# Neighbourhood attention with queries on the partitions and a row maximum, issued between the merge-logit matmuls

### Which function is being tuned?

```python
def hybrid_layer(x, ...):
    h = rms_norm(x, norm_g)
    z = h @ w_in                                   # 1024 -> 10240 columns
    a_val, qkv, c_in, d_in, br_gates, merge_logits = jnp.split(z, IN_SPLITS, axis=-1)
    y_a = fourier_mixer(a_val)                     # 2-D DFT per group
    y_b = neighborhood_attention(q, k, v, rpb)     # softmax(q k / 8 + bias, in the window) v
    y_c = conv_module(c_in, ...)                   # GLU, 31-tap depthwise conv, LayerNorm, swish
    y_d = spatial_gating(d_in, ...)                # LayerNorm, 128x128 mixing, gate
    ys = jnp.stack([y_a, y_b, y_c, y_d], axis=2) * jax.nn.silu(br_gates)
    proj = jnp.einsum('btnw,nwd->btnd', ys, w_branch)
    return x + jnp.sum(jax.nn.sigmoid(merge_logits) * proj, axis=2) @ w_out
```

### What was edited?

- The order of the chunks is 4 to 8, 10, 11 in phase 2; q, k, v and the attention's gate (chunks 1, 2, 3, 9) move to phase 3, where the convolution and the gating are now issued between their 128 groups.
- Phase 4 is the 256 groups of the merge logits with 128 attention steps between them, from the 13th group on. hT stays in SBUF through it.
- A step takes a pair of heads and a tile of 128 queries (8 rows by 16 columns) against 16 rows by 32 columns of keys (12 rows at the upper and lower edge), with the queries on the partitions. Its parts are staggered over four steps.
- The row maximum is taken on the vector engine, the exponential sums its row, GpSimd scales the probabilities by the reciprocal, and PE transposes them for the value matmuls.
- The bias is a host-built table, six times 1280 columns per pair of heads, loaded in three parts; the factor 1/8 goes into q, which is stored in tile order.
- The values are loaded in windows, 16 transfers per quarter. Of the merge weights, `wbr` is loaded in phase 4 at the 81st group, and `wo` after its end.

```diff
-    CHUNKS = [("copy", 1), ("copy", 2), ("tm", 3), ("glu", 4), ("copy", 6), ("tmln", 7), ("gateA", 8),
-              ("gate", 9), ("gate", 10), ("gate", 11)]
+    CHUNKS = [("glu", 4), ("copy", 6), ("tmln", 7), ("gateA", 8), ("gate", 10), ("gate", 11)]
+    ORDER = [0, 4, 5, 6, 7, 8, 10, 11, 1, 2, 3, 9] + [12 + c for c in range(8)]
...
     MIX = []
-    for n in range(256):
-        MIX.append("logits")
-        if n % 3 == 2 and n // 3 < 40:
-            MIX.append("conv")
-        elif n % 3 == 2 and 44 <= n // 3 < 78:
-            MIX.append("gating")
+    for n in range(128):
+        MIX.append("proj")
+        if n < 60 and n % 3 != 2:
+            MIX.append("conv")
+        elif n >= 66 and (n - 66) * 35 // 62 != (n - 65) * 35 // 62:
+            MIX.append("gating")
+
+    MIX2 = []
+    for n in range(256):
+        MIX2.append("logits")
+        if n >= 12 and (n - 12) * 128 // 240 != (n - 11) * 128 // 240:
+            MIX2.append("attention")
+    MIX2 += ["attention"] * 3
...
+                def attention():
+                    for s in range(131):
+                        if s < 128:
...
+                            for h in range(2):
+                                hs = slice(64 * h, 64 * h + 64)
+                                b = bank(("qk", l, s, h), 4 + h)
+                                e.matmul(PS[b][:, 0:nk], lhsT=qv[hs, j % 2, c], rhs=kv[hs, 4 * kg[0]:4 * kg[-1] + 4,
+                                         KEY_COL[c]:KEY_COL[c] + 32], start=True, stop=False)
...
+                            for h in range(2):
+                                e.matmul(PS[4 + h][:, 0:nk], lhsT=ident, rhs=tab[:, 3 * h + KIND[c], at0:at0 + nk], start=False,
+                                         stop=True).then_inc(S["scores"], tick("scores", (l, s, h)))
+                        if 2 <= s < 130:
...
+                            e.wait_ge(S["probs_normed"], at("probs_normed", (l, u, 1)))
+                            b = bank(("pt", l, u), 6)
+                            for h in range(2):
+                                for k in range(len(key_groups(j))):
+                                    ins = e.transpose(out=PSB[b][:, (4 * h + k) * 128:(4 * h + k + 1) * 128],
+                                                      in_=Ps[u % 3][h][:, k * 128:(k + 1) * 128], identity=ident)
+                            ins.then_inc(S["probs_turned"], tick("probs_turned", (l, u)))
+                        if s >= 3:
...
+                            for k in range(len(kg)):
+                                for h in range(2):
+                                    hs = slice(64 * h, 64 * h + 64)
+                                    ins = e.matmul(PS[7][hs, c * 128:(c + 1) * 128], lhsT=vw[:, kg[k], c, hs],
+                                                   rhs=PTs[u % 2][:, (4 * h + k) * 128:(4 * h + k + 1) * 128],
+                                                   start=(k == 0), stop=(k == len(kg) - 1))
...
+                                e.activation(out=Ps[s % 3][h][:, 0:nk], in_=PS[book.bank(("qk", l, s, h))][:, 0:nk], func=AF.Exp,
+                                             bias=negmax[s % 2][:, h:h + 1], accum_out=sums[s % 2][:, h:h + 1]).then_inc(
+                                    S["probs"], frees("probs", (l, s, h), ("qk", l, s, h)))
...
+                                e.tensor_reduce(out=negmax[s % 2][:, h:h + 1], in_=PS[book.bank(("qk", l, s, h))][:, 0:nk],
+                                                axis=mybir.AxisListType.X, op=ALU.max, negate=True).then_inc(
+                                    S["row_maximum"], tick("row_maximum", (l, s, h)))
...
+                            e.reciprocal(out=recs[u % 2], in_=sums[u % 2]).then_inc(S["sums_inverted"], tick("sums_inverted", (l, u)))
...
+                            e.tensor_copy(out=PTs[u % 2].rearrange("p (h k) -> p h k", h=2)[:, :, 0:nk],
+                                          in_=PSB[6].rearrange("p (h k) -> p h k", h=2)[:, :, 0:nk]).then_inc(
+                                S["probs_ready"], frees("probs_ready", (l, u), ("pt", l, u)))
...
+                                e.tensor_scalar(out=Ps[u % 3][h][:, 0:nk], in0=Ps[u % 3][h][:, 0:nk], scalar1=recs[u % 2][:, h:h + 1],
+                                                scalar2=None, op0=ALU.mult).then_inc(
+                                    S["probs_normed"], tick("probs_normed", (l, u, h)))
...
+                phase_end(P0 + 4)
+
                 e.dma_start(out=wo, in_=wout_in.ap()[l].rearrange("(j p) d -> p j d", p=128)).then_inc(
                     S["merge_weights_loaded"], 16)
-                phase_end(P0 + 4)
-
                 if l == L - 1:
```

More of the change, by code:

```diff
@@ L62, in attn_tables @@
 def attn_tables(rpb):
[L63 to L72, removed]
+    out = np.empty((L, 8, 128, 3, 1280), np.float32)
+    qr, qw = np.arange(128) // 16, np.arange(128) % 16
+    for kind, (q0, k0) in enumerate(((0, 0), (16, 8), (48, 32))):
+        qc = (q0 + qw)[:, None]
+        start_c = np.clip(qc - 8, 0, 48)
+        for at, r0, k_row0, nrow in ((0, 24, 20, 16), (512, 0, 0, 12), (896, 56, 52, 12)):
+            kr = (k_row0 + np.arange(nrow * 32) // 32)[None, :]
+            kc = (k0 + np.arange(nrow * 32) % 32)[None, :]
+            r = (r0 + qr)[:, None]
+            start_r = np.clip(r - 4, 0, 56)
+            inside = (kr >= start_r) & (kr < start_r + 8) & (kc >= start_c) & (kc < start_c + 16)
+            dr = np.clip(kr - r + 7, 0, 14)
+            dc = np.clip(kc - qc + 15, 0, 30)
+            out[:, :, :, kind, at:at + nrow * 32] = np.where(inside, rpb[:, :, dr, dc], np.float32(-30000.0))
+    out = out.reshape(L, 4, 2, 128, 3, 1280).transpose(0, 1, 3, 2, 4, 5)
+    return np.ascontiguousarray(out).reshape(L, 4, 128, 6, 1280)
 class Book:
@@ L271, in write, with by_tile, key_groups, table_part @@
     ones6 = A6.bf(128)
+    mixs = [A6.f32(512) for _ in range(2)]
     assert A6.off <= NBF - 22112 + 2 * 16 * XW + 4096
[L275 to L288, removed]
-    assert A4.off <= TOPW, A4.off
+    A4 = Arena(AT0)
+    kT = A4.bf(T)
+    vw = A4.bf(16 * 4 * 128).rearrange("p (r c d) -> p r c d", r=16, c=4)
+    qr = [A4.bf(1024) for _ in range(2)]
+    gr = [A4.bf(1024) for _ in range(2)]
+    assert A4.off <= AT0 + 4 * T
+    A4 = Arena(SH + 2 * T)
+    tab = A4.bf(6 * 1280).rearrange("p (k n) -> p k n", k=6)
+    Ps = [[A4.bf(512) for _ in range(2)] for _ in range(3)]
+    PTs = [A4.bf(1024) for _ in range(2)]
+    negmax = [A4.f32(2) for _ in range(2)]
+    sums = [A4.f32(2) for _ in range(2)]
+    recs = [A4.f32(2) for _ in range(2)]
+    assert A4.off <= TOPW, A4.off
+    TILES = [(hp, j, c) for hp in range(4) for j in range(8) for c in range(4)]
+    KEY_COL = (0, 8, 24, 32)
+    KIND = (0, 1, 1, 2)
+    def by_tile(out, src):
+        return (out.rearrange("p (c r w) -> p r c w", c=4, r=8), src.rearrange("p (r c w) -> p r c w", c=4, r=8))
+    def key_groups(j):
+        return range(max(2 * j - 1, 0), min(2 * j + 3, 16))
+    def table_part(j):
+        return (1, 512) if j == 0 else (2, 896) if j == 7 else (0, 0)
     A7 = Arena(BASE)
@@ L463, in _, with proj @@
                 phase_end(P0 + 2)
-                def logits():
-                    for n in range(256):
[L467 to L472, removed]
+                def proj():
+                    for idx in (1, 2, 3, 9):
+                        wn = "weights_loaded%d" % (POS[idx] % 2)
+                        e.wait_ge(S[wn], at(wn, (l, idx)))
+                        for n in range(32):
+                            if idx == 3:
+                                b = bank(("z", l, idx, 0, n), of=4)
+                                for k in range(8):
+                                    ins = e.matmul(PS[b], lhsT=hT[:, k, n * 128:(n + 1) * 128], rhs=wbuf[POS[idx] % 2][:, k, :],
+                                                   start=(k == 0), stop=(k == 7))
+                                ins.then_inc(S["projected"], tick("projected", (l, idx, 0, n)))
+                            else:
+                                zgroup(l, idx, n // 8, n % 8, 4)
+                            yield
                 def conv():
@@ L521, in _ @@
                 turn[0] = 0
-                parts = {"logits": logits(), "conv": conv(), "gating": gating()}
+                parts = {"proj": proj(), "conv": conv(), "gating": gating()}
                 for part in MIX:
@@ L563, in _ @@
+                turn[0] = 0
+                parts = {"logits": logits(), "attention": attention()}
+                for part in MIX2:
+                    next(parts[part], None)
                 phase_end(P0 + 4)
@@ L732, in conv @@
                             yield
[L734 removed]
+                parts = {"proj": proj(), "conv": conv()}
                 for part in MIX:
@@ new lines, in logits @@
+                def logits():
+                    for n in range(256):
+                        idx, g, blk = 12 + n // 32, n % 32 // 8, n % 8
```

(154 more changed lines are left out.)

463 lines of the change are left out of this document (217 added, 246 removed).

### Where does the old version spend its time?

One profiled execution on the slowest core, in us unless ns is written; L12 is line 12 of the kernel. 1 busy time (PEld: TensorE's weight loads), 2 busy tenths in 40 slices (PEclk: granted clock), 3 DMA queues, 4 the chain that ended last, 5 costly groups with the idle time before them and its releaser, 6 DMA issues.

```text
span 4477.8 us, 68583 instructions; the slowest of 8 cores (4448.7 to 4477.8 us)
## 1 busy us (share of the span) xinstructions
PE 3927.0 (88%) x23488; PEld 1996.0 (45%) x23488; DVE 1871.1 (42%) x2828; ACT 1778.2 (40%) x3118; POOL 435.6 (10%) x426
## 2 busy tenths in 40 slices
PE   4798999989999699699668899999899996977886
PEld 2493444434444366244237644444344444643332
DVE  5452126432323222577565312363133223227776
ACT  2351121325643388343334312123366335853333
POOL 1000002002312110000010000110132112000000
PEclk8668999999999899899876699999999998988988
DMA  5003223436656424677420131335475544545552
GB/s 142 35 2 86 76 66 95 113 106 155 149 165 190 145 69 97 221 232 240 144 94 2 39 99 43 100 89 137 105 176 159 164 138 133 131 128 183 188 183 85
DMA packets 319069, 549.10 MB, mean 123 GB/s; under 512 B 25616, under 2 KB 263568, under 8 KB 297872
## 3 DMA queue, kind: packets, MB, share of 16 engines
q1 hardware_dynamic: 225744, 415.73, 29.1%
q0 software_dynamic: 50496, 61.87, 8.8%
q10 hardware_dynamic: 42496, 67.12, 4.4%
HBM read 389.40 MB, written 209.78 MB: 134 GB/s over the span
## 4 chain that ended last, share of the span: by engine, by line
PE 74%; DVE 8%; DMA 8%; issue 4%; SPq 2%; ACT 2%; POOLq 1%; POOL 0%; ACTq 0%; DVEq 0%
PE ps L384 45%; PE ps L448 5%; DMA sb<-x 4%; PE ps L586 3%; PE ps L559 3%; PE ps L497 3%; PE ps L545 3%; PE ps L546 2%; PE ps L561 2%; DVE sb L1091 2%; PE ps L428 2%; PE ps L427 2%; SPq L1445 1%; DVE sb L841 1%; DMA sb<-w_in 1%
## 5 line engine op out<-in xcount | busy, mean ns | idle before, releaser
L384 PE MATMUL ps<-sb 128*128 128x512 bf16 x9216 | 2050.8, 384 | 78.1 <-DMA sb<-w_in 50.3
L384 PEld LDWEIGHTS ps<-sb 128*128 128x128 bf16 x9216 | 901.9, 99 | 1185.6 <-issue 172.0
L586 PE MATMUL ps<-sb 128*128 128x512 bf16 x2048 | 496.0, 406 | 169.3 <-DVE sb L1071 80.0
L698 ACT ACTIVATE sb<-ps 128x512 bf16<-128x512 f32 x512 | 298.6, 596 | 489.6 <-PE ps L384 489.4
L810 ACT ACTIVATE sb<-ps 128x512 bf16<-128x512 f32 x512 | 290.1, 609 | 362.5 <-PE ps L586 209.5
L586 PEld LDWEIGHTS ps<-sb 128*128 128x128 bf16 x2048 | 207.6, 103 | 455.1 <-issue 247.5
L682 ACT ACTIVATE sb<-ps 128x512 bf16<-128x512 f32 x320 | 191.1, 597 | 469.3 <-PE ps L384 450.7
L754 ACT ACTIVATE sb<-ps 128x448 bf16<-128x448 f32 (+7 forms) x904 | 334.7, 412 | 89.9 <-PE ps L546 60.9
L1091 DVE SCALAR_TENSOR_TENSOR sb<-sb 128x512 bf16<-128x512 bf16 x512 | 319.1, 686 | 101.6 <-DMA sb<-final_g_bc 83.4
L545 PE MATMUL ps<-sb 128*128 128x448 bf16 (+7 forms) x904 | 260.7, 289 | 69.5 <-DMA sb<-vtok 34.1
L933 DVE SCALAR_TENSOR_TENSOR sb<-sb,ps 128x512 bf16<-128x512 bf16 x256 | 175.3, 688 | 229.6 <-ACT sb L682 210.8
(11 more groups left out here) (102 smaller groups left out, 3912.0 us busy)
## 6 DMA issues: line engine op xcount, KB each, us to landing
sb<-x SPq DMA_DIRECT2D x128, 512.0 KB, 5.3
thm<-sb SPq DMA_DIRECT2D x64, 1024.0 KB, 4.6
sb<-thm SPq DMA_DIRECT2D x64, 1024.0 KB, 11.1
sb<-w_in POOLq DMA_DIRECT2D x40, 1024.0 KB, 12.6
sb<-hc SPq DMA_DIRECT2D x64, 540.0 KB, 11.2
sb<-ys ACTq DMA_DIRECT2D x32, 1024.0 KB, 9.0
gu<-sb SPq DMA_DIRECT2D x24, 1024.0 KB, 3.8
ys<-sb SPq DMA_DIRECT2D x16, 1024.0 KB, 4.2
```

The costliest lines, as they stand in the source:

```text
L384: ins = e.matmul(PS[b], lhsT=wbuf[idx % 2][:, k, g * 128:(g + 1) * 128], rhs=hT[:, k, bs512(blk)], start=(k == 0), stop=(k == 7))
L586: ins = e.matmul(PS[b], lhsT=wbr[:, n * 4 + kc, dg * 128:(dg + 1) * 128], rhs=ysb[:, n * 4 + kc, :], start=(kc == 0), stop=(kc == 3))
L698: e.activation(out=stage[sb_][:, bs512(blk)], in_=PS[book.bank(key)], func=AF.Tanh, scale=0.5).then_inc(S["stage_by_act"], frees("stage_by ...
```

### What were the times without the change?

| quantity | value |
|---|---|
| median of 3 runs | 4482.48 us (4476.15 to 4531.3) |
| the profiled execution's own time | 4479.45 us |
| its span, slowest core | 4477.8 us |
| spans of the 8 cores | 4448.7 to 4477.8 us |
| granted TensorE clock, mean by core | 0.912 to 0.917 |
| busy share PE, DVE, ACT, POOL | 88%, 42%, 40%, 10% |
| chain that ended last: PE, of which L384 | 74%, 45% |

### What did the forecast say?

The prediction took the matrix engine to bound every stretch touched: 280 us removed, less 187 of new attention and 45 of losses, saves 48 us a layer, 96 in all, giving 4390 us, range 4290 to 4510.

### Did it help?

The kernel now needs 2.1% more time.

The changed kernel is slower: the ratio of its time to that of the kernel before is 1.0214, 95% interval 1.0133 to 1.0296. The median of its five runs is 4731.23 us (4574.75 to 4945.25) against 4483.16 us; that median contains executions in which one or both dies ran at a lower clock, and the ratio leaves such executions out on both sides, so 4575 to 4593 us is the time to think of.

What follows compares the result with a forecast made beforehand.

Steps and rivals of the forecast that it cites:

- The likeliest case: Whole kernel: faster than the kernel before by over 2%, chance 0.49.
- the range: Whole kernel: a time of 4290 to 4510 us around the predicted 4390 us.
- The slow side: Attention steps: a five-engine chain pacing them at 6 us loses about 130 us more a layer, 4640 us; slower by over 2%: 0.16.
- drained tail: Per layer: an estimated loss of 15 us, counted against the saved matrix work.
- output weights: Start of the merge, where these weights are now loaded: an estimated loss of 15 us a layer.
- The other engines should keep up: Attention steps: about 4.8 us each for the other engines, enough for ScalarE's work and two GpSimd scalings under 0.9 us each.
- the chain that was the rival: Attention step: maximum, exponential, reciprocal, scaling, transpose across five engines; at 6 us a step, 4640 us; slower by over 2%: 0.16.
- 15 us of waits in the convolution: Convolution: an estimated loss of 15 us a layer, its blocks following each other in 18 us where they had 28.
- 1.33 to 1.78 us a step, say 187 us a layer: New attention: matrix work of 120 full steps, 160 to 214 us a layer, taken as 187.
- Both pairs that were in doubt: Attention step: score matmuls 0.44 us, or 0.22 side by side; value matmuls 0.45, or 0.22 if two run together.
- the lower bound of the forecast, 1.33: Attention step: the low end of its matrix work, 1.33 us of a range up to 1.78.
- 280 us: Old attention with its front: 280 us per layer that the change removes.

### Why was the prediction wrong?

The forecast was 4390 us, 48 us a layer saved; the kernel got slower by 2.1%, 30 to 39 us a layer in the phases that the change touches. The likeliest case and the range both missed. The slow side had been given to a chain within a step (maximum, exponential, reciprocal, scaling, transpose) that paces every step at 6 us. That is not what happened: full steps run at TensorE's pace, 5.21 us, and the chain is too slow only in one step of eight.

**Main cause.** TensorE, which the forecast took to be busy throughout, waits. In layer 1 it stands idle for 28 to 37 us, by core, in the phase with the convolution and the gating, where the kernel before had 0 to 5, and for 32 to 44 us in the phase of the logits and the attention. With the waits of the attention's phase removed the ratio to the kernel before was 1.0031 instead of 1.0218, and with one more projection chunk in the convolution's phase as well 0.9935. So two sets of waits, which TensorE need not have, turn a gain of 0.65% into a loss of 2%. The new attention, as it stands, gains nothing: with the rearranged projections kept and the old attention put back behind the logits, the kernel took 1.0196 of the time before (1.0165 to 1.0228).

Term by term, in us for layer 1, medians of the eight cores (a gain is positive):

| term | forecast | measured |
|---|---|---|
| old attention and its front, gone | 280 | 268 |
| new attention, without waits | -187 | -219 |
| waits in its phase | 0 | -37 |
| pause ahead of the merge (drained tail 15, output weights 15) | -30 | -13 |
| convolution and gating packed into half the groups | -15 | -30 |
| one more phase change | 0 | -6 |
| sum | 48 | -37 |

The sum comes near the 39 us by which the phases got longer. The sizes come from the runs: 219 is the phase without waits, 662 us, less 443 for the logits, and 37 is what it took longer with them (699).

**"The other engines should keep up", with two scalings on GpSimd "under 0.9 us each".** This is the step that failed: the sum held no wait at all in the attention's phase, and there were 37 us. One part is GpSimd. The bound came from a 2048-wide product of two tensors (3.6 us, a quarter of it per 512 columns). The scaling by a per-partition scalar takes 1562 ns for 128x512, from the groups by form in that phase:

```profile
L1310 POOL TENSOR_SCALAR sb<-sb 128x512 bf16<-128x512 bf16 x192 | 297.7, 1562 | 193.1 <-DVE sb L1125 193.0
```

Two of them are 3.1 us, and ahead of them, in VectorE's order, stand the next step's two row maxima of 0.69 and the reciprocal of 0.16: 4.7 us in all. That fits into a step with two logit groups, 5.2 us, but not into every eighth step, which has one and lasts 3.5: 16 waits of up to 1.4 us, each in such a step, 18.6 us a layer. So the chain that was the rival did cost time, in 16 of the 128 steps. The other part is a queue, which no term of the sum held: 64 value transfers ahead of the first logit stores cost 24.8 us in layer 1 on the slowest core, 12.7 to 20.9 on the others. Spreading the transfers and giving half the scalings to VectorE shortened the phase by 39 us a layer.

**"15 us of waits in the convolution."** Mis-sized: 30 us net. The phase is some 40 us longer than its matmuls, and the phase that the chunks left got rid of 9 to 12 us of waiting for weights. The forecast had the convolution's blocks follow each other in 18 us instead of 28. In the traces it was 21.6 instead of 30.2, but 19.9 of the 21.6 are matmuls: the wait is 1.6 to 1.9 us a block, 9.9 us in all. ScalarE takes its work in order, and the copy that the next mean matmul needs stands behind a table load and a logarithm that wait for VectorE's variance. Most of the idle time lies elsewhere, in the starts and tails of convolution and gating, such as 5.5 us before the first taps. With one more chunk to fill the time, the waits for the mean matmul went and the two projection phases together lost 12 to 15 us a layer. Another order on ScalarE was not tried. VectorE's normalisation product (128x512 in float32) has a mean of 1430 ns in the packed phase and had 688 before; it stayed at 1323 with the additional chunk, when the waits were gone, so it does not explain them by itself, and why it is slower stays open.

**"1.33 to 1.78 us a step, say 187 us a layer."** The range held for a full step, but at its upper end, and the layer's 219 us lie just above the 160 to 214. A full step, by the timeline of the changed kernel:

```profile
1240.41 3.63 PE L392 MATMUL ps<-sb 128*128 128x512 bf16 x16
1243.97 0.39 PE L567 MATMUL ps<-sb 64*128 64x512 bf16 x2
1244.29 0.61 PE L574 MATMUL ps<-sb 128*128 128x512 bf16 x2
1244.73 0.61 PE L583 MATMUL ps<-sb 128*128 128x128 bf16 x8
1245.28 0.41 PE L599 MATMUL ps<-sb 128*64 128x128 bf16 x8
1245.62 3.63 PE L392 MATMUL ps<-sb 128*128 128x512 bf16 x16
```

From one run of logits to the next it is 5.21 us, of which 16 x 0.216 are the logits: 1.75 us for the step. Both pairs that were in doubt do run side by side: the two half-row score matmuls take one pass. But each change of the array's shape goes with 0.09 to 0.12 us: 16 logit matmuls last 3.46 us and the score matmuls start after 3.56; a pass of 512 columns is 0.216 us and the bias starts after 0.32; and likewise before and after the value matmuls. Four changes a step are some 0.4 us, near 50 us a layer: the lower bound of the forecast, 1.33, plus a term that it lacked. Widening the value matmuls to the whole array, which takes two changes away and streams 0.22 us more in a full step, left the phase as long as it was (700.6 against 702.6 us).

**"280 us" of old attention and front.** They went, but the stretch that gave the 246 us of attention ends at 1801 us, 12 us after its last matmul at 1788.6 on that core. From first to last matmul it is 235 us (median), so 268 with the front.

**What held, and what came cheaper.** The matmuls of logits and projections kept their pace. Drained tail and output weights were forecast at 30 us; the pause ahead of the merge grew by 13 (27.4 to 40.4 us). With the old attention put back, where the output weights load earlier, it was 26.6, but what the weights and what the tail have of the 13 was not run apart.

### What carries over to other kernels?

When work is moved to fill an engine's idle time, cost the place that it leaves, too: here the convolution had hidden behind twice as many matmuls. For every engine in a new chain take the duration of the very instruction from a trace or bound it upwards, and put the longest engine's step against the shortest period of the schedule, not the mean one. Look at what stands ahead of the first store or the first result in each in-order queue when a phase begins.

### What did the runs show of the hardware?

- Where the matmuls change between the full array and half of it, the next one starts about 0.1 us late, for half the rows (3.56 us instead of 3.46) and for half the columns (0.149 instead of 0.056) alike. For the columns a run shows it: with full-width value matmuls the delay ahead of them went. The Trainium skill, "TensorEngine Tiling (Array Packing)", section Key Properties, says that changing the tiling mode drains the engine; the trace agrees that such a change takes time, and gives the price. Eight half-width matmuls of 128 columns gained no more than the two changes around them cost (700.6 against 702.6 us for the phase).
- The same 128x512 scaling in bf16 took 1562 to 1716 ns on GpSimd and 355 ns on VectorE. The Trainium skill, "GPSIMD Engine Reference", section Engine selection, calls operations with one input roughly line-rate on GpSimd; here they are more than four times slower than on VectorE, and the measurement decides. How much of it is GpSimd's own pace and how much contention with VectorE was not tried.
- Small transfers held their queue: 16 loads of 32 KB took 7.6 to 16.7 us of SyncE's time, 0.5 to 1 us each, and the first store behind 64 of them was issued at 1158 us, 52 us after the first of them.
